# Loading the first two streams' x by halves of its columns, in a decoder layer on eight cores

**Trace summary.** How to read it: one execution, slowest core, us unless ns; L and a number is a source line. 1 busy time by engine, 2 the same in 40 slices (tenths; PEclk the granted TensorE clock), 3 DMA queues, 4 the chain that set the end, 5 groups by cost and what they waited for, 6 DMA issues and landing times.

```text
span 1533.0 us, 27526 instructions; the slowest of 8 cores (1530.3 to 1533.0 us)
## 1 busy us (share of the span) xinstructions
PE 1520.3 (99%) x8955; PEld 860.9 (56%) x8955; DVE 819.0 (53%) x1586; ACT 761.9 (50%) x1311; POOL 231.2 (15%) x441
## 2 busy tenths in 40 slices
PE   8999999999999999999999999999999999999998
PEld 5555555555555555555555555555555555555557
DVE  5522129887885867762115621266845897425142
ACT  4311236877855777451225411345954798334233
POOL 3010011100110111110101121211111111111110
PEclk9999999999999999999999999999999999999999
DMA  9698976697797587598778885855575555555562
GB/s 196 146 229 184 214 167 184 167 198 186 181 191 183 183 181 232 137 224 196 157 200 265 229 233 188 170 202 183 179 239 188 180 180 201 183 187 186 188 215 82
DMA packets 80186, 291.76 MB, mean 190 GB/s; under 512 B 8944, under 2 KB 9328, under 8 KB 80048
## 3 DMA queue, kind: packets, MB, share of 16 engines
q0 software_dynamic: 62480, 224.39, 59.0%
q1 hardware_dynamic: 17568, 65.61, 11.3%
HBM read 291.05 MB, written 61.30 MB: 230 GB/s over the span
## 4 chain that ended last, share of the span: by engine, by line
PE 96%; DMA 3%; DVE 1%; issue 0%; ACT 0%; POOL 0%; DVEq 0%; ACTq 0%; POOLq 0%; SPq 0%
PE P L822 40%; PE P L874 26%; PE P L844 18%; PE P L897 7%; PE P L907 4%; DMA xs<-xin 2%; PE P L974 1%; DMA wring<-wall 1%; DVE hy L1487 0%; POOL xs L1507 0%; DVE big L1492 0%; PE P L963 0%; PE P L943 0%; ACT L1178 0%; PE P L956 0%
## 5 line engine op out<-in xcount | busy, mean ns | idle before, releaser
L822 PE MATMUL P<-hy,wring 128*128 128x416 bf16 (+1 forms) x3520 | 627.9, 339 | 0.0
L822 PEld LDWEIGHTS P<-hy,wring 128*128 128x128 bf16 x3520 | 344.8, 98 | 272.9 <-issue 1.6
L874 PE MATMUL P<-hy,wring 128*128 128x416 bf16 (+2 forms) x2240 | 412.0, 338 | 0.1
L874 PEld LDWEIGHTS P<-hy,wring 128*128 128x128 bf16 x2240 | 218.9, 98 | 173.3 <-issue 1.4
L844 PE MATMUL P<-big,wring 128*128 128x416 bf16 (+4 forms) x1980 | 315.9, 319 | 0.3 <-DMA wring<-wall 0.3
L1253 DVE TENSOR_TENSOR big<-P,fp 128x416 bf16<-128x416 f32 (+1 forms) x213 | 123.7, 588 | 314.2 <-PE P L822 308.3
L1009 ACT ACTIVATE fp<-P 128x416 f32<-128x416 f32 (+1 forms) x213 | 108.7, 515 | 352.2 <-PE P L822 351.7
L1534 POOL DMA_DIRECT2D wring<-wsc x300 | 158.4, 528 | 780.3 <-PE P L822 296.4
L844 PEld LDWEIGHTS P<-big,wring 128*128 128x128 bf16 x1980 | 181.6, 98 | 128.4 <-issue 0.9
L1024 ACT ACTIVATE fp<-P 128x416 f32<-128x416 f32 (+1 forms) x115 | 59.0, 513 | 174.3 <-PE P L844 154.0
L1534 POOL DMA_DIRECT2D wring<-wall x127 | 67.2, 533 | 478.6 <-PE P L822 267.7
(11 more groups left out here) (111 smaller groups left out, 1068.1 us busy)
## 6 DMA issues: line engine op xcount, KB each, us to landing
wring<-wsc POOLq DMA_DIRECT2D x300, 512.0 KB, 3.8
wring<-wall POOLq DMA_DIRECT2D x109, 512.0 KB, 9.9
wsc<-wring SPq DMA_DIRECT2D x100, 512.0 KB, 9.2
yout<-big SPq DMA_DIRECT2D x6, 832.0 KB, 7.5
wring<-wall POOLq DMA_DIRECT2D x18, 256.0 KB, 7.4
xs<-xin SPq DMA_DIRECT2D x4, 832.0 KB, 8.4
xs<-xin POOLq DMA_DIRECT2D x7, 416.0 KB, 12.7
xs<-xin POOLq DMA_DIRECT2D x2, 832.0 KB, 34.9
```

The costliest lines, as they stand in the source:

```text
L822: mm = e.matmul(bank(i, *key)[:, 0:n - a], block_of(i, *unit, b0 + k), src, start=(k == 0), stop=(k == KC - 1))
L874: mm = e.matmul(bank(i, *key)[:, po:po + n - a], block_of(i, *unit, b0 + k), hbf[s][:, k, a:n], start=(k == 0), stop=(k == KC - 1))
```

**Timings so far.**

- median of three executions: 1534.1 us
- the profiled execution: 1534.63 us
- its slowest core, span: 1533.0 us
- the other cores' spans: 1530.3 to 1532.8 us
- TensorE busy: 1520.3 us
- VectorE busy: 819.0 us
- ScalarE busy: 761.9 us
- GpSimd busy: 231.2 us

**Task.**

```python
def _rmsnorm(x, g):
    return x * rsqrt(mean(x * x) + EPS) * g

def _swiglu(x, w_gate, w_up, w_down):          # 1024 -> 2816 -> 1024
    return (silu(x @ w_gate) * (x @ w_up)) @ w_down

def _layer(x, buf_a, buf_b, h0, p):
    x = x + 0.5 * _rmsnorm(_swiglu(_rmsnorm(x, g_ffn1_pre), ffn1), g_ffn1_post)
    m = _mixer(_rmsnorm(x, g_mix_pre), ...)    # short convolution and RG-LRU branches
    x = x + _rmsnorm(m, g_mix_post)
    x = x + 0.5 * _rmsnorm(_swiglu(_rmsnorm(x, g_ffn2_pre), ffn2), g_ffn2_post)
```

**Change tried.** Streams 0 and 1 load x as four pieces of four chunks by 208 columns, where it was four pieces of two chunks by 416; the host lays x out to match. Squares, sums and the products by the gain are made half by half. Chunk 0 of stream 0, and chunks 0 and 1 of stream 1, make their products on the first 208 columns for gate and up first, and then on the other 208, into the same banks. The warming matmuls change in number. The lists of turns and of buffers are new throughout; GpSimd now issues six units of weights ahead of stream 1's x where it issued two.

```diff
-XSTEP = [2, 2, 4, 4, 4]
+XSTEP = [4, 4, 4, 4, 4]
+HALVES = ((0, 208), (208, 416))
+SPLIT = {0: 1, 1: 2}
...
-WARM = (50, 14, 14, 8, 4, 24)
+WARM = (50, 12, 8, 8, 4, 8)
...
     "pe": (
-        "0s0s0s0s0s0s0s0s0s0s0s0s0s0m0m0m0m0m0m0m0m0m0m0m0m0m0m0m0m0m1s1s1s1s1m1m1s1m1s1s1m1m1s1m1m1m1m1m1m1m0m1m"
...
+        "0s0s0s0s0s0s0s0s0s0s0s0s0s0s0s0s0s0s0s0s0s0m0m0m0m0m0m0m0m0m0m0m0m0m0m0m0m0m0m0m0m0m0m0m0m0m0m0m0m0m0m0m"
+        "0m0m0m0m0m0m0m0m0m0m0m0m0m0m0m0m0m0m0m0m0m0m0m0m0m0m1s1s1m1s1m1s1s1m1s1s1m1m1s1m1s1m1s1m1s1m1m1s1m1m1s1m"
...
     "pool": (
-        "0x0x0x0w0w1x1x1x1x0w0w0w0w0g0w0w0w0w0w2x2x0w0w0w0w1w1w1w1w1w1w0w0w0w0w0w0w0w0w0w0w0w0w0w0w0w0w0w0w1w1w0w"
+        "0x0x0x0w0w0w0w0w0w1x1x1x1x0g0w0w0w0w0w2x2x0w0w0w0w1w1w1w1w1w1w0w0w0w0w0w0w0w0w0w0w0w0w0w0w0w0w0w0w0w0w0w"
...
+            def product(f, hc, x, t0, t1):
+                a = o if f == 2 else 0
+                raw = f == 1 and hc < st.early
...
+                step = 1 if i == 0 and raw else 2 if hc < 3 else KC
+                for k in range(KC):
+                    if k and k % step == 0:
+                        yield
+                    made = [("dn", "xg", h, k) for h, (h0, h1) in enumerate(st.halves) if t0 < h1 and h0 < t1] if raw \
+                        else [("dn", "h", (1, 3)[f - 1], k)]
...
+                    src = xgbf[s][:, k, t0:t1] if raw else hbf[s][:, k, a + t0:a + t1]
+                    mm = e.matmul(bank(i, *key)[:, t0:t1], block_of(i, *unit, b0 + k), src,
+                                  start=(k == 0), stop=(k == KC - 1))
+                if t1 == n - a:
+                    mm.then_inc(*sig(i, "pm", *key))
+                yield
...
             def ffn(f):
+                if f == 1:
+                    for hc in range(SPLIT.get(i, 0)):
+                        for x in range(2):
+                            yield from product(f, hc, x, *HALVES[0])
                 for hc in range(HC):
                     yield from gate_up(f, hc)
...
-                e.dma_start(out=XS[st.s][:, k0 * st.n:(k0 + step) * st.n],
-                            in_=rows(xin, st.c0 * KC + k0 * st.n, step * st.n)).then_inc(x_landed[i][p], 16)
+                block = rows(xin, (st.c0 + h0) * KC + k0 * (h1 - h0), step * (h1 - h0))
+                e.dma_start(out=xs3(st)[:, k0:k0 + step, h0:h1],
+                            in_=block.rearrange("p (k t) -> p k t", k=step)).then_inc(x_landed[i][p], 16)
```

More of the change, by code:

```diff
@@ L191, in thread_events @@
     for f in (1, 2, 3):
-        t["ps"] += [("pre", f, k) for k in (range(KC) if sum_by_matmul(i, f) else [KC - 1])]
+        t["ps"] += [("pre", f, h, k) for h in range(2) for k in range(KC)] if sum_by_matmul(i, f) else [("pre", f, 0, KC - 1)]
         if i == 0 and f == 1:
@@ L218, in thread_events @@
     for f in (1, 2, 3):
-        t["an"] += [("s", f, k) for k in range(KC - 1 if sum_by_matmul(i, f) else KC)] + [("pl", f), ("pe", f)]
+        if sum_by_matmul(i, f):
+            t["an"] += [("s", f, h, k) for h in range(2) for k in range(KC - 1)]
+        else:
+            t["an"] += [("s", f, k) for k in range(KC)]
+        t["an"] += [("pl", f), ("pe", f)]
         for run in range(NRUNS if f == 3 and st.last else 1):
@@ L248, in thread_events @@
         if f == 1 and st.early:
[L249 to L252, removed]
+            for h in range(len(st.halves)):
+                t["dn"] += [("xg", h, k) for k in range(KC)] + ([("s", 1, h, KC - 1)] if sum_by_matmul(i, 1) else [])
+        if not sum_by_matmul(i, f):
             t["dn"] += [("ad", f, k) for k in range(1, KC)]
@@ L354, in half_tiles @@
         if sum_by_matmul(i, f):
-            for k in range(KC):
-                t["s", f, k] = [("ps", "pre", f, k)]
+            for h in range(2):
+                for k in range(KC):
+                    t["s", f, h, k] = [("ps", "pre", f, h, k)]
         else:
-            t["ad", f] = [("ps", "pre", f, KC - 1)]
+            t["ad", f] = [("ps", "pre", f, 0, KC - 1)]
         if f == 3 and st.last:
@@ new lines @@
+        "0m0m1m0m1m0m0m1m1m0m0m1m1m1m0m1m1m0s1m1m1m1m1m1m1m1m1m1m1m1m0s2m2m1s2m0m2m0m0m2m0m0m0m0m0m0m0m0m0m0m0m0m"
+        "0m2m2m2m2m2m0r0r2m2m2m2m0m1s0m0m0m0m0m0r0r1m2m1m2m1m2m1m1m1m1m1m1m1m1m1m1m1m1m1m0r0r2m2m1r1r2m2m2m2m1m1m"
+        "1m1m1m1m1r1r0m0m1m0m0m1m1m0m0m0r0r1m0m0m1r1r2m0m0m0r0r2m2m0m0m1m1m0m0m0r0r1r1r2m2m0m0m2m2m0m0m2m0m0m2m2m"
+        "2m2m0m0r0r0m0m0m1m0m0m0r0r1m1m0m0m1m1m1m1r1r0m0m1m1m1m0m0m1m0m0m1r1r1m0m0m1m1m1m1m1m1m1m1r1r0m0m0m0m0m0m"
+        "1r1r1m0m0m1m1m0m0m1m1m2m2m1m1m2m1m1m2s1m1m1m1m1m1m1m0m0m1m0m0m1m1m0m0m1m2s1m1m1m1m2m2m1m2m2m2m2m2m2m2m2m"
@@ new lines @@
+        "2m2m2m2m2m2m2m2m2m2m2r2r2m2m2r2r2m2m2m2m0m0m2m0m0m2m0m0m2r2r2m2m0m0m2m0m0m2m2r2r2m2m2m2m2r2r2m2r2r2m2m2m"
+        "2m2m2m2m1m2r2r1m1m1m1m1m1m1m1m1m1m1m1m2m2m0m0m2m0m0m2m2m2m2r2r0m0m0m0m1m1m0s2m2m2m2m2m1m1m1m1m1m1m2m2m2m"
+        "2m2m2m2m2m2m2m0s2m1s2m2m2m0m0m2m0m2m0m0m0m0m0m0m0m0m0m0m0m0m0m0m0m0m0m0m0m0m0m2m2m2m2m2m2m1s2m2m2m2m2m2m"
+        "2m0m2m2m0m0m0m1m1m1m1m1m1m1m1m1m1m1m1m1m1m1m1m1m1m1m1m1m1m1m1m1m1m1m1m2m2m2m2m2m2m1m1m2s1m1m1m1m1m1m1m1m"
+        "0m0m0m0m0m0m0m0m0m0m0m0m0m0m0m0m0m0m0m0m0m0m0m0m0m0m0m0m0m0m2s0m0m1m1m1m1m1m1m1m1m0m0m1m0m1m1m0m0m1m1m0m"
@@ new lines @@
+        "0m1m0m1m1m0m0m1m0m0m1m1m0m0m1m1m1m1m0m1m1m0m0m0m0m1m1m0m2m2m2m2m2m2m0s2m2m1m2m2m2m2m2m2m2m2m1m1m1m1m1m1m"
+        "1m1m1m1m1m1m1m3s1m2m2m2m2m2m2m2m2m2m2m2m1s2m2m2m2m2m2m2m2m2m2m2m2m2m2m2m2m2m2m2m4s2m2m2m2m2m2m2m2m2m2m2m"
+        "2m2m2m2m2m3m3m3m3m3m3m3m3m3m3m3m3m3m3m3m3m3m3m3m3m3m3m3m3m3m3m3m3m3m3m3m3m3m3m3m3m3m3m3m3m3m3m3m3m3m3m3m"
+        "3m3m3m3m3m3m3m3m3m3m3m3m3m3m3m3m3m3m3m3m3m3m3m3m4m4m4m4m3m4m4m4m4m3m3m3m3m3m3m3m3m4m4m4m4m4m4m3s4m4m4m4m"
+        "4m4m4m4m4m4m4m4m4m4m4m4m4m4m4m4m4m3s4m4m4m4m4m3m3m3m3m3m3m3m3m4m4m4m4m4m4m2m4m4m3r3r3m3m3m3m3m3m3m3m3m3m"
@@ new lines @@
+        "3m3m3m3m3m3m3m3m3m3m3m3m3m3m3m3m3m3m3m3m3m3m3m3m3m3m3m4m4m4m4m4m4m3m4m4m3m3m4s3m3m3m3m3m3m3m3m3m3m3m3m3m"
+        "4s3m3m3m4m3m3m3m4m4m4m4m4m4m4m4m4m4m4m4m4m4m4m4m4m4m4m4m4m4m4m4m4m4m4m4m4m4m4m3m4m4m4m4m4m4m3m3m3m3m3m3m"
+        "3m3m3m3m3m3m4m4m3s4m4m4m4m4m4m4m4m4m4m4m4m4m4m4m4m4m4m4m4m4m4m4m4m4m4m4m4m4m4m4m4m4s4m4s4m4m4s4m4m4s4m4m"
+        "4m4s4m4m4s4s4m4m4s4m4m4s4m4m4m4s4m4m4s4m4m4m4s4s4m4s4m4m4m4s4m4m4s4m4m4s4s"),
+    "act": (
+        "0i0n0n0n0n0n0n0n0n0n0n0n0n0n0n0n0n0e0e0f1n1n1n1n1n1n1n1n1n1n1n1n1n1n0i1n1n0i1e1e0f1e0f1f1f1f1f2n2n2n2n0f"
+        "2n2n2n2n0f0f2n2n2e1f0f2e1f0f1f1f1f0f0f2f2f2f2f0f2f0f0f2f0f2f0f2f0f0f2f0f2f0f1f0f1f1f1f0f0f0f0f1f1f0f0f1f"
+        "0f0f1f1f0f0f1f0f0f0f0f1f1f1f1f0f0f1f1f0n0n1f1f0n0n1f0n0n1f0n0n1f0n0n1f1f1f1f0n1f0n2f2f1n1n0c1n1n0c2f1n1n"
+        "1n2f0h1n1n1n2f0g0g2f0g0g0g0g0c1n0y1n0c2f0h0c0c0g0g2f0g0g0g0g1c0h1c0y2f0g1h0g2f1g1g1g0g1g0g1g2f2f1g0g0g1c"
+        "1y1c0y1h1c1c1g1g1g1g1h0c0c1g1g1c0h1y0g0g1c0g0c0g0c1g1g1g2f1g0h2f1h0g1g0g1g0g0g0y0c0g0c1y0g0h0g0g2f2f0y1g"
+        "0f1g0f0g0g2f2f0g1g0g1g0g1g0g1g2f2f0c0y0c0f0f1y2f2f0h0g0g0g0c0g0c0g0g1c0h0y0g0g1c0g1h0g0f0f0g0g1c1c0y0f0f"
+        "1g1g1h1g1g1g1g0f1f1f1y0f1g1g1f0f1g1g1g1g1c1c1y1f1h1c1c1g1g0f1g1g0f1h1g1g0f1g1y1g1g0f1g1g1g1f0f1y1f1f2f2f"
+        "1f1f2f2f1f2n2n1f2n2n1f2n2n1f2n2n0f2n2n1f0f1f0f2n2n1f1f1f2c2c2h2c2c2h2g2g2g2c2g2c2g2h2g2g2g2g2c2c2g0f2y2g"
+        "2h2g0f2y0f2g2g2g2c2g2c0f2h2g2g0f2y2g2g2g2c2g2c2g2h2g2g2f2g2y2f2f2f2c2c2g2h2g2g2g2g2g2g2y2g1f1f2g2g2g2g2g"
+        "2y2g1f1f1f2g2g1f2y2c2c0f0f2h0f0f0f0f0f0f2f2f2g2g0f0f0f0f0f0f0f0f1f1f1f1f2f2f2f2g0n2g0n2g1f2g1f1f1f0n0n1f"
+        "2y1f1f1f1f1f0n0n1f1f2f2f0n0n0n2f0n2f2f2f0n1n0n1n2f2f2f0f1n1n1n1n0f1n1n0f1n1n2f2f2f1n1n2f2f2f0f2f2f2f2f0f"
+        "1f1f1f1f1f2f2f2f2f2f2f2f2f2f2f2f2f1f2n2n1f1f2n2n2n2n1f2n2n1f2n2n0f0f0f0f0f0f0f0f0f0f0f0f0f0f0f2n2n0f1f1f"
+        "1f1f0f1f1f0f0f1f0f0f1f0f0f1f0f0f1f0f0f1f1f0f0f0f0f1f1f0f0f2f0n0n1f1f2f1f1f1f1f3n3n3n3n1f1f3n1f1f3n3n3n1f"
+        "1f3n3n1f1f2f2f2f1n1n2f2f2f2f2f4n4n4n4n2f2f4n4n2f4n4n2f4n4n2f2f2f2f2f2f2f2f3f3f3f3f3f3f3f3f3f3f3f3f3f3f3f"
+        "3f3f3f3f3f3f3f3f3f3f3f3f3f3f3f4f3f3f3f3f3f3f3f3f4f3n3n4f3n3n4f3n3n4f3n3n4f3n3n4f4f4f3n3n4f4f3c3c4f3h4f4f"
+        "4f3g3g3g3g3g3c3g3c3y3h3c2f2f2f2f3h3c2f2f2f2f3g3g3g3g3c3c3g3h3g2f2f3y3g3g3g3c3c3g3g3h3g3g3g3g3c3c3g3y3g3h"
+        "3g3g3f3f3g2f2f3y3f3f3c3c3g3h3g3g2f2f3g3g3g2f2f3g3y3g4f4f3g3g4f3y2n2n3c3c3g3f3g3f3h3g3g3g3g4f4f4f3y4f4f4f"
+        "3g3g3g4f3g4f3g3g4f4f3y4f4f4f4f4f4f4f4f4f4f3f3f3f4n4n3f4n4n3f4n4n3f4n4n3f4n4n3f3f3f4n4n3f3f3f4c4c4h4c4c4g"
+        "4g4g4g4h4g4c4g4c4g4g4y4g4g4c4h4c4g4g4g4g4g4y4g4c4h4c3f4g4g3f4g4g4g4y4g4c4h4c4g4g4g4g4g4y4g4f4h4f4f4f4c4c"
+        "4g4g4g4g4g4y4g4c4h4c3f3f4g4g4g3f4g4g4y4g4h4g4g4f4f4f4y4f4g4g4f4g4g3f4g3f4g3f3f3f3f4y3f3f3f3f3f3f3f3f3f3f"
+        "4f4f3n3n4f3n3n4f3n3n4f3n3n4f3n3n4f4f4f3n3n4f4f3f4f4f4f4f3f3f3f3f3f3f3f3f3f3f3f3f3f4f4f4f4f4f4f4f4f4f4f4f"
+        "4f4f4f4f4f3f4n4n3f3f4n4n4n4n3f4n4n3f4n4n3f3f3f4n4n3f3f3f3f4f4f4f4f4f4f4f4f4f4f3f3f3f3f3f3f3f3f3f3f3f3f4f"
+        "3n3n4f4f4f4f4f4f4f4f4f4f4f4f4f4f4f4f4f4f4f4f4f4f4f4f4f4f4f4f4f4n4f4n4f4f4f4f4f4f4f4f4f4f4n4n4f4f4f4f4f4f"
+        "4f4f4n4n"),
@@ new lines @@
+    "dve": (
```

(166 more changed lines are left out.)

96 lines of the change are left out of this document (14 added, 82 removed), and 238 rows, old and new, of the table TENANTS.

**Effect.** The edit hardly moved the run time (+0.26%).

The change makes the kernel slower: 1536.72 us against 1534.07 us, medians of nine executions each; the ratio is 1.0026, with a 95% interval of 1.0014 to 1.0037. The profiled execution took 1536.72 us, its slowest core 1535.2 us, the other cores 1529.6 to 1534.5 us.

The account below looks back on a forecast made before the run. The prediction took TensorE to bound the kernel over the whole span. It summed 1.9 us of waiting plus 1.0 us of warming less 1.0 us for halves to about 2 us less: 1532.0 us, range 1528.5 to 1535.5.

Parts of the forecast that it names:

- That only the opening counts: Whole span: TensorE is busy 1520.3 of 1533.0 us and gapless from 24.83 us, so only the opening's lost time can be won.
- That the start hardly moves: Opening: the first product stays near 13.95 us, as stream 0's square sums stay first and x and first weights land as before.
- The wait of 1.9 us for stream 1's x: Opening, before 24.83 us: TensorE's 1.9 us wait for a square of stream 1's x mostly goes.
- 1.0 us of warming: Opening, between 13.95 and 24.83 us: 1.0 us of the 1.5 us of warming matmuls is saved.
- The second stream's halves: Opening, at about 22.5 us: work on stream 1's first half can begin before its second half has landed; no separate size.
- The rival that the prediction named: Opening: four weight units delay stream 1's x by 5.6 us to 28.6 us, TensorE mostly stands; about 1537 us; no chance given.
- The cost of the halves: Opening: 48 products made as two of 208 columns cost about 1 us more, from 98 ns weight loads against half of 177 ns.
- The low clock: Opening: first products run with the granted clock at 0.66, some 1.5 us lost; claimed to stay, so no gain.

**Why the prediction was wrong.**

The prediction was about 2 us faster, 1532.0 us, and the kernel became 2.65 us slower. The main cause of the measured outcome is the new order of turns: it brings TensorE to units of weights (blocks that are loaded together into one buffer) that have not landed. The order alone, with x and all work on it by full columns as before, took 1536.23 us where before took 1533.77 us. With the loads of streams 0 and 1 cut to half from the first down projection on, the same order took 1533.13 us, 0.2 us more than the kernel before with the same cut (1532.91 us). The second cause is the halves themselves: the whole change with the cut loads took 1534.36 us, 1.2 us more than its order alone. These parts are near what one comparison of times resolves (each ratio is known to about 0.1%, 1.5 us). A difference in the mean span of the eight cores is known to about 0.4 us: by it the order costs 2.0 us as it is and 0.6 us with the cut, and the halves add 0.6 us to it, or 0.7 us with the cut. So waits for these loads are some 1.3 us of the order's 2.0 us; what the other 0.6 us is stays open.

- **That only the opening counts: the step that failed.** The sum held that from 24.83 us on TensorE runs without a gap and took that to hold after the change, though every list of turns and buffers was new. In the changed kernel TensorE waits at 156, 177, 201 and 563 us for a weight unit, 0.4 to 1.3 us each on the slowest core, and idles 3.88 us between 60 and 1450 us there instead of 0.96 us. A unit is issued when one of the eleven buffers of weights comes free. At the first three places it goes out 0.5 to 0.6 us after that and lands 9.35 to 10.40 us later, while the new alternation of gate and up with down products comes to it 9.8 us after the buffer was free, which is 0.4 to 1.3 us too soon. The page of the profile of before gives the landing time, 9.9 us, so this could have been asked of any order; what the new lead would be was not in the rows of before.

- **That the start hardly moves: wrong too, and that is the halves.** The prediction let x and the first weights land as before and the first product start near 13.95 us. On average of the eight cores the first product starts at 14.69 us after the change and 13.63 us before; with the new order alone it starts at 13.37 us, with the halves alone at 14.92 us. The first piece of x lands 4.2 us after its issue where it took 3.8 us, with 672 packets on its queue instead of 288 for the same bytes. How much of the later start is the transfers and how much the smaller operations behind them, no run separates.

- **The wait of 1.9 us for stream 1's x: right in place, wrong as a gain.** That wait fell to 0.29 us. Others took its place: the waits of stream 0's sums are 2.6 us in all where they were 2.2 us, the first weights are waited for 0.5 us, and the first product starts at 14.18 us instead of 13.95 us. TensorE's idle time in the first 60 us fell only from 5.95 to 5.49 us on average of the cores (60 us less the busy time of each). Nor does the new order alone show the 1.9 us of waiting and 1.0 us of warming that were to be won: its mean span less the idle time between 60 and 1450 us is 1530.5 us, where it was 1530.9 us before, in one profiled execution each.

- **The second stream's halves.** The first half was to be worked on while the second landed. The first piece of it landed at 23.8 us, where all of x had been there at 23.0 us before, and the last of the second at about 28.5 us. The rival that the prediction named, x pushed back by 5.6 us to 28.6 us, had the transfers right. TensorE did not stand for most of that: stream 0's products carried it to 24 us, and it worked on halves until 30.13 us, where 4.2 us of work took 5.72 us. That this rival's time, about 1537 us, is the one measured is luck, since it rested on TensorE standing there.

- **The cost of the halves: mis-sized.** The estimate was 1 us, from weight loads of 98 ns on TensorE alone, against 88 ns for half a product. By the medians it is 1.2 us in the new order, but 4.3 us in the order of before (1538.03 us), and weight loads are not what shows: of stream 0's half products 24 stand in the 2.14 us from 15.55 to 17.69 us, 89 ns each, half of a whole one's 177 ns. The operations of the other engines did not halve: a square of 208 columns takes ScalarE 359 ns where 416 take 549 ns, and a product by the gain takes VectorE 351 ns on average where it took 443 ns. The 28 squares of the two streams take 8.4 us where 14 took 7.0 us, and 32 products by the gain 9.3 us where 16 took 6.4 us, in a stretch where TensorE waits for both, 2.0 us for squares from ScalarE and 0.9 us for those from VectorE. The Trainium skill ("VectorE: DVE Perf Modes", section on the TRN2 errata) states a fixed cost per instruction for operands in SBUF, on ScalarE 224 cycles at 1.2 GHz beside one per column, which gives an estimate of 360 ns for 208 columns and 533 ns for 416; the trace agrees, with 359 and 549 ns.

- **The low clock.** The prediction let it stay. In the trace it is at 0.66 from 14.0 to 18.3 us on the slowest core before, after sums with 0.4 to 0.8 us of waiting between them, and at 1.00, its upper level of 2.4 GHz, on the slowest core after. In the first part of that stretch weight loads follow each other at 0.35 us, twice the 0.177 us of later, so the clock is at the lower level of 1.2 GHz there. But over the first 24 us it is below 1.00 on three cores before (0.93, 0.93, 0.98) and on four after (0.86, 0.93, 0.93, 0.93), so that the change neither removed it nor brought it.

- **Where the sum closes.** On average of the cores the span grows by 1.49 us and the idle time between 60 and 1450 us by 1.34 us, which leaves the opening even. These are one profiled execution each. Over all executions behind the ratios the mean span grows by 2.5 us, 1530.4 to 1532.9 us, so about 1 us more than the profiles account for, and the profiled execution of before was 1.1 us above its average. On the slowest core the idle time grows by 2.9 us and the span by 2.2 us. The time is that of the slowest of eight cores, and waits that hit some cores more than others count there in full.

The order and the halves do not add up: alone they cost 2.5 and 4.3 us, together 2.65 us by the medians. The mean idle time between 60 and 1450 us is 2.42 us with the order alone and 1.92 us with both, so an opening that runs later seems to give the weights more time to land; that was not tried by itself. Left open too is which exchange of turns or buffers made the lead too short, since the lists were changed as a whole.

**What to carry to other kernels.**

When a change comes with a new order of work, read the whole span for what each unit's lead was, from the moment its buffer comes free to its use, against the landing time in the trace: an order that comes back to a buffer 9.8 us after freeing it, when issue and landing take 9.9 to 11 us, pays at every such place, and the core that waits longest sets the time. Halving the columns of small operations on ScalarE and VectorE halved only part of their time here, 549 to 359 ns, so it can pay only where they wait for the data and not where they set the pace. Ask of a finer cut of the input what it does to the transfers themselves, too: here the first piece came later with the same bytes. To tell a new order from the work that it carries, run each alone, and then once more with the suspected transfers cut short in both and in the kernel before.

**What was not expected of the hardware.**

Loads of 512 KB of weights that are converted from float32 on the way landed 9.2 us after issue, and those of the same 512 KB that are read as bfloat16 3.9 us (medians from 60 to 600 us before the change). Half as many converted bytes landed in 4.5 us (140 to 210 us, the changed kernel with the cut loads). The Trainium skill ("DMA: Bandwidth & Descriptors", section on the anatomy of one DMA) gives a fit of 2.0 us and the bytes at 436 GB/s, an estimate of 3.2 us for 512 KB, counting the bytes that land; the loads that are not converted come near it, the converted ones, which read twice the bytes, take three times that beside the other traffic of this stretch, and no run here took them alone.

The same 416 KB of x, cut into four chunks of 208 columns instead of two of 416, took longer from issue to landing: the first piece 4.2 to 4.7 us on average of the cores in the four kernels with halves, 3.7 to 3.9 us in the four without.
